# A hybrid decoder layer on one core: the stores at the end of the mLSTM stage, and the branch outputs issued by another engine

**Trace summary.** The page is one execution under the profiler, slowest core; times in us unless marked ns, Lnnn a source line. Parts: engine busy times, 40 slices in busy tenths (PEclk is TensorE's granted clock), DMA queues, the critical chain, the costliest instruction groups (busy, mean ns, idle before and its releaser), DMA issues. The chain is left out here.

```text
span 2196.5 us, 35629 instructions
## 1 busy us (share of the span) xinstructions
PE 2073.3 (94%) x12956; PEld 2011.6 (92%) x12956; DVE 846.3 (39%) x1390; ACT 448.0 (20%) x869; POOL 637.8 (29%) x433
## 2 busy tenths in 40 slices
PE   7999999999999899977998999999999999997797
PEld 7999999988989799977898989999999999997787
DVE  4001444443464366635465433213213312345323
ACT  4112333311111122212122122002002101202321
POOL 5323222322222122212243323333233333222441
PEclk9999999999999899998899999999999999998998
DMA  7231111143432455426545111111111111111012
GB/s 188 84 87 39 58 54 49 49 126 110 123 108 77 125 163 153 146 84 213 154 128 165 38 48 48 44 42 48 48 48 48 47 39 47 48 48 41 27 37 98
DMA packets 239182, 182.70 MB, mean 83 GB/s; under 512 B 15746, under 2 KB 212426, under 8 KB 238988
## 3 DMA queue, kind: packets, MB, share of 16 engines
q1 hardware_dynamic: 229708, 162.82, 25.4%
q10 hardware_dynamic: 9408, 18.99, 2.4%
HBM read 147.69 MB, written 34.12 MB: 83 GB/s over the span
## 5 line engine op out<-in xcount | busy, mean ns | idle before, releaser
L136 PE MATMUL acc<-x_hi,w_hi 128*128 128x344 f32 x2688 | 879.9, 327 | 38.1 <-DVE x_lo L1784 15.5
L136 PE MATMUL acc<-x_lo,w_hi 128*128 128x344 f32 x2688 | 865.0, 322 | 0.0
L136 PE MATMUL acc<-x_hi,w_lo 128*128 128x344 f32 x2688 | 864.5, 322 | 0.0
L106 POOL TENSOR_SCALAR w_hi<-w_raw 128x1024 fp32r<-128x1024 f32 (+2 forms) x176 | 184.5, 1048 | 1292.1 <-PE acc L136 1096.3
L136 PEld LDWEIGHTS acc<-x_hi,w_hi 128*128 128x128 f32 x2688 | 511.0, 190 | 51.0 <-issue 18.7
L136 PEld LDWEIGHTS acc<-x_lo,w_hi 128*128 128x128 f32 x2688 | 511.0, 190 | 2.3 <-issue 2.3
L136 PEld LDWEIGHTS acc<-x_hi,w_lo 128*128 128x128 f32 x2688 | 510.7, 190 | 0.0
L109 POOL TENSOR_TENSOR w_lo<-w_raw,w_hi 128x1024 fp32r<-128x1024 f32 (+2 forms) x176 | 398.7, 2265 | 14.7
L136 PE MATMUL acc<-z_hi,w_hi 128*128 128x344 f32 x768 | 246.6, 321 | 0.0
L136 PE MATMUL acc<-z_hi,w_lo 128*128 128x344 f32 x768 | 245.6, 320 | 0.0
L136 PE MATMUL acc<-z_lo,w_hi 128*128 128x344 f32 x768 | 245.4, 320 | 0.0
(11 more groups left out here) (288 smaller groups left out, 1841.5 us busy)
## 6 DMA issues: line engine op xcount, KB each, us to landing
w_raw<-in_w_in SPq DMA_DIRECT2D x64, 512.0 KB, 4.2
page<-in_cache_k SPq DMA_DIRECT2D x64, 256.0 KB, 2.8
v_page<-in_cache_v SPq DMA_DIRECT2D x64, 256.0 KB, 2.7
w_raw<-in_w_up SPq DMA_DIRECT2D x32, 512.0 KB, 4.0
w_raw<-in_w_down SPq DMA_DIRECT2D x32, 512.0 KB, 4.0
merge_gate<-merge_gates SPq DMA_DIRECT2D x24, 516.0 KB, 3.8
merge_gates<-gate_out ACTq DMA_DIRECT2D x16, 516.0 KB, 3.3
y_raw<-branch_outputs SPq DMA_DIRECT2D x9, 688.0 KB, 7.0
```

Of the source, the lines that this page charges most:

```text
L106: nc.gpsimd.tensor_scalar(k.w_hi[:, par, 0:kb, :], k.w_raw[:, par, 0:kb, :], 1.0, 1.0, ALU.mult, ALU.mult).then_inc(k.w_rounded, 1)
L136: mm = k.nc.tensor.matmul(k.acc[:, c, 0:CW], w[:, par, i, :], x[:, i, cols], start=(i == 0 and j == 0), stop=(i == kb - 1 and j == 2))
```

**Starting point.**

| | before |
|---|---|
| median of three runs | 2197.42 us |
| profiled execution's own time | 2198.25 us |
| its span | 2196.5 us |
| TensorE busy | 2073.3 us (94%) |
| VectorE, ScalarE, GpSimd busy | 39%, 20%, 29% |
| mean granted TensorE clock | 0.968 of full speed |
| landing of a value page (256 KB), of a weight block (512 KB), of y_m (256 KB) in the stage | 2.7, 4.1, 4.6 us |
| landing of the decode output (16 KB), of the matrix state (256 KB), of the normaliser (2 KB) | 3.0, 7.7, 9.9 us |
| issue of four value pages one after the other at the stage's start | 4.06 us |
| VectorE, four page operations after the first page | 1.14 us and 0.23 us until the next |

**Task.**

```python
def step(carry, xs):          # one chunk of tokens
    C, n, m = carry
    ...
    num = s[..., None] * einsum('bhtd,bhde->bhte', qc, C) + einsum('bhts,bhse->bhte', w, vc)
    den = s * einsum('bhtd,bhd->bht', qc, n) + sum(w, axis=-1)
    hc = num / maximum(abs(den), exp(-m_t))[..., None]
    ...
    C = decay[..., None, None] * C + einsum('bhs,bhsd,bhse->bhde', wk, kc, vc)
    n = decay[..., None] * n + einsum('bhs,bhsd->bhd', wk, kc)
    return (C, n, m_new), hc

ym = sigmoid(mo) * hm         # the branch's output; C and n of the last chunk are outputs too
```

**Change tried.** The sync engine now issues y_m in every pass, behind its own loads, where ScalarE did it before. At the stage's end the matrix state goes out first, then the last y_m, then the decode output. The normaliser, a column per head in the state tile, is turned by TensorE into four rows, copied by VectorE and stored as rows of 512 bytes.

```diff
--- before.py
+++ after.py
@@ -1064,12 +1064,13 @@
         page = k.sb(ctx, "v_page", [P, RING, W])
         y_dec = k.sb(ctx, "y_dec_s", [P, H, B])
         v_sum = k.sb(ctx, "v_sum", [P, H, P])
+        n_rows = k.sb(ctx, "n_last_rows", [H, P])
         y = k.acc[:, 0, 512 - B * H:512].rearrange("p (b h) -> p b h", h=H)
         q = k.ps(ctx, "ml_ps", [P, 5, 512])
         s = {n: k.sem(ctx, "ml_" + n) for n in (
             "staged", "spread_ready", "pe1", "args_ready", "expo_ready", "weights_ready", "v_ready", "kw_ready", "pe2",
             "inter_ready", "num_ready", "h_ready", "pe3", "state_ready", "y_ready", "y_sent", "state_out",
-            "table_in", "page_used", "weighed", "dec_summed", "dec_done", "dec_read", "dec_out")}
+            "table_in", "page_used", "weighed", "dec_summed", "dec_done", "dec_read", "dec_out", "n_turned", "n_ready")}
         landed = [k.sem(ctx, f"v_page_landed{i}") for i in range(RING)]
         gate_sent = [k.sem(ctx, f"gate_sent{b}") for b in range(NB)]
 
@@ -1090,23 +1091,31 @@
                 def load(c, b, par):
                     load_weights(k, sp, base + c * NB + b, par, w_in[:, :, bass.ds((c * NB + b + FIRST_GATE) * P + C_G, P)])
 
+                def send_y(c):
+                    sp.wait_ge(s["y_ready"], c + 1 + 1)
+                    sp.dma_start(k.branch[0, :, :, bass.ds(c * P, P)], y_m[:, :, :]).then_inc(s["y_sent"], 16)
+
+                sp.sem_inc(s["y_sent"], 16)
                 with sp.Fori(0, TB - 1) as c:
                     load(c, 1, 1)
                     pages(c, 0)
                     load(c, 2, 0)
                     pages(c, 1)
+                    send_y(c)
                 load(TB - 1, 1, 1)
                 pages(TB - 1, 0)
                 load_weights(k, sp, base + TB * NB, 0, then, H)
                 pages(TB - 1, 1)
+                sp.wait_ge(s["state_ready"], TB + 1)
+                sp.dma_start(io["C_prompt"][0, 0].rearrange("h d e -> d h e"), state[:, :, 0:P]).then_inc(s["state_out"], 16)
+                send_y(TB - 1)
                 sp.wait_ge(s["dec_read"], 1)
                 sp.dma_start(k.branch[2, :, :, T:TT], y_dec[:, :, :]).then_inc(s["dec_out"], 16)
-                sp.wait_ge(s["state_ready"], TB + 1)
-                sp.dma_start(io["C_prompt"][0, 0].rearrange("h d e -> d h e"), state[:, :, 0:P]).then_inc(s["state_out"], 16)
-                sp.dma_start(io["n_prompt"][0, 0].rearrange("h d -> d h").unsqueeze(2), state[:, :, P:V1],
-                             allow_slow_non_contiguous=True).then_inc(s["state_out"], 16)
+                sp.wait_ge(s["n_ready"], 1)
+                sp.dma_start(io["n_prompt"][0, 0], n_rows[:, :]).then_inc(s["state_out"], 16)
                 sp.wait_ge(s["state_out"], 32)
                 sp.wait_ge(s["dec_out"], 16)
+                sp.wait_ge(s["y_sent"], TB * 16 + 16)
 
             @block.gpsimd
             def _(pool):
@@ -1176,11 +1185,13 @@
                         if slot == 4:
                             new_state(c)
                 pe.drain().then_inc(s["dec_done"], 1)
+                pe.wait_ge(s["state_ready"], TB + 1)
+                nc.tensor.transpose(q[0:H, S_, 0:P], state[:, :, P:V1].rearrange("p h o -> p (h o)"), k.ident[:, :])\
+                    .then_inc(s["n_turned"], 1)
 
             @block.scalar
             def _(act):
                 act.sem_inc(s["expo_ready"], 1)
-                act.sem_inc(s["y_sent"], 16)
                 for b in range(NB):
                     act.sem_inc(gate_sent[b], 16)
                 act.preload_act_table_set(EXP_LN)
@@ -1217,9 +1228,6 @@
                                 op = nc.scalar.activation(inter[:, h, :], pair(INTER[h // 2])[:, h % 2, :], ACT.Copy,
                                                           scale=k.exps[:, E_STATE, bass.ds(c, 1), h])
                             op.then_inc(s["inter_ready"], 1)
-                    act.wait_ge(s["y_ready"], c + 1 + 1)
-                    act.dma_start(k.branch[0, :, :, bass.ds(c * P, P)], y_m[:, :, :]).then_inc(s["y_sent"], 16)
-                act.wait_ge(s["y_sent"], TB * 16 + 16)
                 for b in range(NB):
                     act.wait_ge(gate_sent[b], TB * 16 + 16)
 
@@ -1296,6 +1304,8 @@
                 dve.wait_ge(s["dec_done"], 1)
                 dve.wait_ge(k.acc_free, (base + TB * NB) * NCH + NCH)
                 nc.vector.tensor_copy(y_dec[:, :, :], y.rearrange("p b h -> p h b")).then_inc(s["dec_read"], 1)
+                dve.wait_ge(s["n_turned"], 1)
+                nc.vector.tensor_copy(n_rows[:, :], q[0:H, S_, 0:P]).then_inc(s["n_ready"], 1)
     k.blocks = base + TB * NB
 
 
```

**Estimate beforehand.** TensorE was taken to set the pace, hardly waiting in a steady pass but waiting for stores at the stage's end. The sum was 2197.4 + 27 (loop waits) - 7.5 (stage's end) = 2217 us, range 2201 to 2233.

**Outcome.** Slower: a run takes 2.8% more time than it did.

The changed kernel takes 2258.85 us (median of four runs, 2256.42 to 2259.85), the kernel before took 2197.14 us beside it (2193.31 to 2197.55). The ratio is 1.0285, with an interval of 1.0269 to 1.0301; by this ratio the change costs 62.6 us (59.1 to 66.1). The profiled execution took 2258.1 us, and its trace spans 2256.3 us. The mean granted TensorE clock fell from 0.968 to 0.959, while TensorE's matmuls are the same but for one more.

A forecast was written before the change was run, and what follows sets the result against it.

The forecast's parts named there:

- That the loads would be late and TensorE would wait: In the loop, the next weight load and first four pages stand behind the wait for y_m, leaving TensorE waiting 3 to 5 us.
- How late the first half of the pages would end: In the loop, VectorE's work on the first four pages ends at 929 to 931 us instead of 924.6.
- this split would move along: In the loop, GpSimd's split comes later as its weights do, still slowing the four pages by some 2.7 us.
- About 3 to 5 us remain as a TensorE wait in each of seven passes: 20 to 33 us, say 27: In the loop, the delay of the first four pages, less slack, becomes TensorE wait, adding 27 us in all.
- the slack: In each pass, 0.5 us at first, and a second before TensorE's sum: VectorE ends at 962.39, TensorE starts at 963.50.
- That the stage's end gives back about 7.5 us: At the stage's end, normaliser rows land in about 3 us; the state store sets the end near 982.4 instead of 989.90.

**Why the prediction was wrong.**

The main cause of the measured outcome is the order of the sync engine's program. The wait for y_m was put ahead of the next pass's weight load and of its first four value pages, which used to be issued 17 to 20 us before y_m was finished. So the pages came late, VectorE weighed them late, and TensorE waited for their sum and then worked at the lower clock: the seven passes of the loop became 70.8 us longer, while the stage's end gave 9.1 us back. With the same transfers on the same queue, but y_m issued behind those loads, the kernel took 2186.74 us against 2195.44 us before: the 62.6 us of loss turn into 9.7 us of gain (both by the ratio).

**That the loads would be late and TensorE would wait: right.** The forecast said slower, because the pages come late, VectorE weighs them late, and TensorE waits for their sum in seven passes. The waits stand in the trace, and with the new issuer alone, at the old end of the stage, one run took 2262.02 us.

**How late the first half of the pages would end: right, but two misses cancel in it.** Forecast were 12.6 to 14.6 us after the end of y_m (8.2 us before); it is 14.3 us in the pass that begins at 807.22, and 13.9 to 14.6 us in all seven. The first page was forecast 4.9 to 7.1 us after the end of y_m and came after 7.9 us (7.5 to 8.2): its issue began 2.9 us after the end of y_m, behind the issues of y_m and of the weight load, for which the forecast had some 2, and the page was there 5.1 us after that. Against that, the four pages lost only 1.4 us to GpSimd's first split of weights (the first page took 2.30 us instead of 0.87) and not 2.7. That this split would move along was right: it began 6.0 us after the end of y_m instead of 2.3. With only the pages behind y_m, and the weight load ahead of it, the kernel took 2237.07 us; with only the weight loads behind y_m it took 2184.43 us. So the pages are what counts, and the weight load only when it is issued before them.

**The step that failed: "About 3 to 5 us remain as a TensorE wait in each of seven passes: 20 to 33 us, say 27".** The forecast took the delay of the first half of the pages, less the slack, as the whole cost of a pass. Each pass became 10.1 us longer, 70.8 us in all: 6.9 us of wait and 3.2 us beyond it. Two things were missing.

- The second half of the pages. The forecast let GpSimd's first split of a weight block move along with its late weights, but did not see that the last four of the eight pages would move into the second split. That split starts when TensorE has finished its third slot and did not move (16.3 us after the end of y_m). The page that meets it takes 3.23 us instead of 1.14 us, and 2.15 us in the last pass, whose split is half as large. The waits of TensorE are 48.6 us in the seven passes, 6.9 us in each.
- The price of a wait beyond its length. The forecast put it at nothing. After each wait TensorE's clock is at 1.2 GHz instead of 2.4 GHz, for up to 20 matmuls and the sum before them; the stretch of 8.5 us after one wait has a granted clock of 0.55. The other 22 us are what is left of the 70.8 us; an estimated 20 us of them count up as slow matmuls and slow sums. With the wait filled by 36 matmuls the clock stayed at 1.00, the seven passes took 20.2 us less and the kernel 2239.91 us instead of 2258.85 us, with the pages as late as ever. By "TensorE: Matmul & The Clock Gate" of the Trainium skill (section "What's actually happening"), the clock depends on how busy TensorE has been recently; the trace agrees, with 0.55 after an idle stretch of 6.35 us and 1.00 after the same stretch filled.

Both could be read from the kernel before. Its first pass has no earlier pass in which to fetch its pages, so it already ran much as all passes run now. VectorE's and TensorE's timeline of the kernel before:

```profile
735.56 3.10 DVE L1244 TENSOR_SCALAR v_sum<-v_page,dec_prob 128x128 f32<-128x128 f32 x4 [4.44 <-DMA v_page<-in_cache_v]
```

```profile
754.29 1.86 PE L1163 MATMUL acc<-ones,v_sum 128*128 128x1 f32 x8 [6.73 <-DVEq L1249]
756.01 0.63 PE L136 MATMUL acc<-x_hi,w_hi 128*128 128x344 f32 x1
756.45 0.49 PE L136 MATMUL acc<-x_lo,w_hi 128*128 128x344 f32 x1
```

A late first page, a wait of 6.73 us and then matmuls at the lower clock: from its start (730.42) to that of the next pass (769.06), as VectorE begins them, the pass took 38.6 us and not 29.45. Those 9.2 us, seven times, are 64 us, close to the 70.8 us that came. That it comes so close is in part chance. Its first page was there 5.1 us after the start of the pass and not some 8, but two pages lost more to the splits (3.10 and 4.11 us, against 2.30 and 3.23 us), and its first 11 matmuls were slow (0.287 us apart) behind a wait of 3.90 us ahead of the stage, which a later pass does not have.

**That the stage's end gives back about 7.5 us: right, a little low.** The forecast had the matrix state's store, 7.7 us long, set the end; the next stage began 6.7 us after that store's issue and 2.8 us after the normaliser's. The time from the last y_m to the next stage's first matmul fell from 23.5 to 14.5 us, 9.1 us; with the new end alone the kernel took 2189.13 us against 2195.44 us, a gain of 7.7 us by the ratio.

**What to carry to other kernels.**

An engine that issues transfers works through its program in order, so a store that waits for the end of a pass holds up every load written behind it. Put such a wait where the engine would wait anyway: here, behind the next pass's loads and ahead of the pages whose buffers are not yet free, it is free. To price a loss of prefetch, look at the first pass of the loop in the old trace: it runs without one, and shows the wait, the new meetings of engines and the lower clock behind the wait in one number, an estimate (64 us here, where 70.8 us came) that start-up effects can push either way. And a wait of a TensorE that sets the pace is to be counted with the slow matmuls behind it, here about 3 us on top of 7.

**What the runs showed of the hardware.**

- A wait of 4.5 us left as long a stretch at the lower clock behind it as one of 6.35 us: the slow spacing lasted from 830.7 to 835.9 us in the kernel with only the pages behind y_m, and from 794.7 to 799.9 us in the changed kernel. In the changed kernel's next pass the slow spacing ended after about half as many matmuls, behind a wait of equal length (6.36 us). So the price of a wait differs from pass to pass (39.1 to 40.5 us for six passes, and 37.9 us for the last, whose wait is 5.28 us), and its length alone does not give it.
- A shorter wait did not escape it. In the last pass of the kernel with only the pages behind y_m, TensorE waited 3.00 us, went on at the full rate until 1013.4, 2.0 us after the wait, and then ran 11 matmuls some 0.287 us apart (granted clock 0.53 from 1013.40 to 1017.00).
- In the passes read here, VectorE's work on the pages is slow where GpSimd makes a split, and only there. Four operations that add a page to the running sum take 1.14 us, and 1.9 to 3.9 us where a split meets them; with the first split moved behind them, in the kernel with only the weight loads behind y_m, all of the first half stand at 1.14 us. The four operations on the first page, which read no running sum, go from 0.87 to 2.30 us beside a split. "SBUF — State Buffer" of the Trainium skill, section "Who interferes with whom", says that a VectorE operation with two inputs in SBUF contends with GpSimd's reads; that fits the operations which read the page and the running sum, but does not cover those on the first page, which read the page and a weight.
- The normaliser, 2 KB, took 9.9 us to land as a column of single elements per partition and less than 3 us as four rows (the next stage starts 2.8 us after its issue). Its place changed with its form: the column was issued 0.9 us behind the 256 KB of the matrix state, the rows 3.9 us behind them. No run separates the two.
